# Four weight splits moved from the start of either attention: three ahead of the third score round, one to the output projection

## The diff under test

In both engines' programs the call `split_until(c + 8 + RING)` at the end of "attproj" is taken out, and `split_until(c + 7 + RING)` is put between the first two rounds and the third round of the first pair's scores and exponentials. Before "attproj" ends, chunks up to c + 10 are thus split, and chunk c + 11 at the first `split_until` of "project". ScalarE and VectorE keep at all other places what they did.

```diff
@@ ScalarE, attproj
                     split_until(c + 4 + RING)
-                    pair_exp(st["a"] // 2, 0, (0, 1, 2))
+                    pair_exp(st["a"] // 2, 0, (0, 1))
+                    split_until(c + 7 + RING)
+                    pair_exp(st["a"] // 2, 0, (2,))
                     act.wait_ge(chunk_used, c + 8)
                     F(VB[:, 2:4, 512:1024], PS[(g + 1) % 2][:, 2:4, :], ACT.Copy).then_inc(v_half, 1)
-                    split_until(c + 8 + RING)
@@ VectorE, attproj
                     split_until(c + 4 + RING)
-                    pair_scores(st["a"] // 2, 0, st["fox"], g + 2, (0, 1, 2))
+                    pair_scores(st["a"] // 2, 0, st["fox"], g + 2, (0, 1))
+                    split_until(c + 7 + RING)
+                    pair_scores(st["a"] // 2, 0, st["fox"], g + 2, (2,))
                     dve.wait_ge(chunk_used, c + 8)
                     nc.vector.tensor_copy(VB[:, 0:2, 512:1024], PS[(g + 1) % 2][:, 0:2, :]).then_inc(v_half, 1)
                     dve.wait_ge(v_half, 2 if st["fox"] else 4)
                     dve.sem_inc(bank_free, 1)
-                    split_until(c + 8 + RING)
```

## The program it belongs to

```python
def fox_attention(h, w_in, b_f, q_gain, k_gain, w_o):
    proj = h @ w_in
    q, k, v, f_logit = jnp.split(proj, [d_, 2 * d_, 3 * d_], axis=-1)
    q = rms_norm(q..., q_gain) * (FOX_HEAD_DIM ** -0.5)
    k = rms_norm(k..., k_gain)
    cum_f = jnp.cumsum(jax.nn.log_sigmoid(f_logit + b_f), axis=1)
    # per block of 128 queries
    s = q @ k^T + cum_f[queries] - cum_f[keys], masked causally
    outs.append(softmax(s) @ v)
    return o @ w_o

def hybrid_attention_mixer(x, w_in, w_out, ...):
    proj = x @ w_in                       # qa, ka, va, qb, kb, vb
    oa = dilated_mixture_attention(qa, ka, va, slopes[:A_HEADS])
    ob = differential_attention(qb, kb, vb, slopes[A_HEADS:], lam)
    return concatenate([oa, rms_norm_2(ob, b_sub_norm) * (1.0 - lam_init)]) @ w_out
```

## Where the time went without the edit

| | |
|---|---|
| median of 3 runs | 3075.47 us |
| profiled execution | 3076.29 us, its span 3074.5 us |
| TensorE matmul busy | 2987.9 us (97%) |
| VectorE busy | 1638.1 us (53%) |
| ScalarE busy | 1129.1 us (37%) |
| GpSimd busy | 159.2 us (5%) |
| one split on ScalarE (L453) | 1056 ns, 501 of them |
| one split on VectorE (L776) | 1232 ns, 501 of them |
| L1303 matmuls in the last value group, from start to start | 0.227 us |
| window 1342 to 1352 us (first attention begins) | TensorE busy 3.05 us, VectorE 9.00, ScalarE 7.15, GpSimd 6.78; clock 0.68, DMA share 0.80 |
| window 1352 to 1440 us | TensorE busy 86.71 us, clock 0.98, DMA share 0.32 |
| window 1976 to 1986 us (second attention begins) | TensorE busy 2.41 us, VectorE 9.56, ScalarE 5.77, GpSimd 0.00; clock 0.73, DMA share 0.78 |
| window 1986 to 2050 us | TensorE busy 57.04 us of 64, clock 0.94, DMA share 0.29 |

### One profiled run, no edit

One profiled execution on the slowest core, in us unless ns is written; L12 is line 12 of the kernel. 1 busy time (PEld: TensorE's weight loads), 2 busy tenths in 40 slices (PEclk: granted clock), 3 DMA queues, 4 the chain that ended last, 5 costly groups with the idle time before them and its releaser, 6 DMA issues. The chain is left out here.

```text
span 3074.5 us, 35940 instructions
## 1 busy us (share of the span) xinstructions
PE 2987.9 (97%) x13700; PEld 2432.8 (79%) x13700; DVE 1638.1 (53%) x2165; ACT 1129.1 (37%) x1509; POOL 159.2 (5%) x305
## 2 busy tenths in 40 slices
PE   6999989999999999999999999899999999999999
PEld 5888868888788887867888878667888877788887
DVE  7645556544554336865433347655635558655453
ACT  4322233322332224554432234454423336443241
POOL 0100001100010000031000000020000003000000
PEclk8999989999999999999999999999999999999999
DMA  7645515645263322342222222322232322232322
GB/s 276 233 157 180 188 50 193 203 137 173 93 226 104 98 100 73 111 155 86 89 96 96 96 83 84 135 85 85 89 105 90 106 83 83 77 101 96 96 95 70
DMA packets 100225, 366.82 MB, mean 119 GB/s; under 512 B 11088, under 2 KB 11520, under 8 KB 100112
## 3 DMA queue, kind: packets, MB, share of 16 engines
q1 hardware_dynamic: 76944, 277.08, 27.6%
q0 software_dynamic: 23168, 88.17, 8.6%
HBM read 363.03 MB, written 2.18 MB: 119 GB/s over the span
## 5 line engine op out<-in xcount | busy, mean ns | idle before, releaser
L776 DVE TENSOR_TENSOR wl<-raw,wh 128x1024 fp32r<-128x1024 f32 x501 | 613.1, 1232 | 1059.7 <-ACT wh L453 1058.6
L453 ACT ACTIVATE wh<-raw 128x1024 fp32r<-128x1024 f32 x501 | 524.4, 1056 | 1249.3 <-PE PS L1303 1201.6
L1303 PE MATMUL PS<-HH,wh 128*128 128x512 f32 x2484 | 969.9, 390 | 13.5 <-issue 6.0
L1303 PE MATMUL PS<-HL,wh 128*128 128x512 f32 x2484 | 968.7, 390 | 0.0
L1303 PE MATMUL PS<-HH,wl 128*128 128x512 f32 x2484 | 968.3, 390 | 0.0
L1303 PEld LDWEIGHTS PS<-HH,wh 128*128 128x128 f32 x2484 | 467.7, 188 | 113.6 <-issue 6.4
L1303 PEld LDWEIGHTS PS<-HH,wl 128*128 128x128 f32 x2484 | 467.7, 188 | 97.6
L1303 PEld LDWEIGHTS PS<-HL,wh 128*128 128x128 f32 x2484 | 467.8, 188 | 97.1
L1303 PE MATMUL PS<-AH,wh 128*128 128x512 f32 x848 | 331.1, 390 | 4.8 <-DVEq L1229 3.2
L1303 PE MATMUL PS<-AL,wh 128*128 128x512 f32 x848 | 330.8, 390 | 0.0
L1303 PE MATMUL PS<-AH,wl 128*128 128x512 f32 x848 | 330.8, 390 | 0.0
(11 more groups left out here) (239 smaller groups left out, 2792.0 us busy)
## 6 DMA issues: line engine op xcount, KB each, us to landing
raw<-in_stream SPq DMA_DIRECT2D x501, 512.0 KB, 3.4
acc<-in_stream POOLq DMA_DIRECT2D x86, 512.0 KB, 4.8
piece<-in_stream POOLq DMA_DIRECT2D x42, 512.0 KB, 4.7
arena<-in_stream SPq DMA_DIRECT2D x16, 512.0 KB, 11.6
TBa<-negcum POOLq DMA_DIRECT2D x8, 640.0 KB, 5.4
TBa<-in_alibi POOLq DMA_DIRECT2D x8, 640.0 KB, 4.8
TBb<-negcum POOLq DMA_DIRECT2D x4, 640.0 KB, 4.5
piece<-negcum POOLq DMA_DIRECT2D x4, 640.0 KB, 5.6
```

The costliest lines, as they stand in the source:

```text
L453: F(wh[:, r, :], raw[:, r, :], ACT.Copy).then_inc(hi_done, 1)
L776: TT(wl[:, r, :], raw[:, r, :], wh[:, r, :].bitcast(F32), ALU.subtract).then_inc(lo_done, 1)
L1303: mm = MM(PS[g % 2][:, j, :], l, x, start=(first and i == 0), stop=(last and i == 2))
```

## Timing with the edit

New time over old: 0.9958, so close to no change.

The kernel with the change takes 3061.98 us (median of 6 runs, 3061.45 to 3065.46), the kernel before in the same comparison 3075.59 us (3073.83 to 3076.88). The ratio is 0.9958, with a 95% interval of 0.9945 to 0.9971: 13.6 us faster.

What follows compares the result with a forecast made beforehand. TensorE, busy for 97% of the span, was taken to pace the kernel. About 11.2 us saved at the two attentions' hand-overs (6.1 less some 0.2, plus 5.3) took 3075.5 to 3064.3 us, range 3060.5 to 3067.5.

Steps and rivals of the forecast that it cites:

- The splits set the wait, split by split: At both attentions' starts, VectorE's four splits between value copy and second pair's scores keep TensorE idle; 6.1 and 5.3 us.
- The 0.2 us that I took off the first: At the first attention, some 0.2 of the 6.1 us may stay as waiting for the scores' matmuls.
- The first pair's third score round isn't held back: Three splits moved into VectorE's 9.84 us of idle time end at about 1336.8, ahead of the scores at 1337.93.
- My strongest case against the gain: Third split late, third round held back, earlier attention waits for GpSimd's tables: 3077 us; slower by over 0.2% given 0.02.
- The fourth split is free at the output projection: At the output projection's start, six half-chunks (16 us) pass before the fourth split is read, so it costs nothing.
- The clock: the term that was mis-sized: Shorter idle time may spare a little of the clock's drop (0.68 granted in 1342 to 1352); only the range's lower side.
- GpSimd's tables have microseconds to spare: GpSimd's bias tables for the third pair were said to have some microseconds to spare.
- the weight loads move away from these tables: With the splits moved, the weight loads move away from GpSimd's third-pair bias tables; no size given.

## Review

### Why the prediction was right, and where a term was too small

**The main cause.** The change makes the kernel 13.6 us faster (3061.98 against 3075.59 us) because VectorE no longer runs four weight splits between its value copy and the second pair's scores, for which TensorE was waiting. TensorE's wait, from its matmuls for the second pair's first two rounds of scores to those for that pair's third round, fell from 8.95 to 3.12 us at the first attention and from 8.17 to 3.12 us at the second: 10.88 us of the 14.69 by which the attentions became shorter in the traces. The other 3.81 us came behind the wait, up to the output projection: 2.35 us at the first attention, shown below to be TensorE's clock, and 1.46 at the second, where the granted clock points to the same cause but the runs show it only in part.

**The splits set the wait, split by split: right.** I forecast 5.9 and 5.3 us, together 11.2, from VectorE's timeline; the waits became shorter by 5.83 and 5.05. The 0.2 us that I took off the first for VectorE's own remaining wait I forgot at the second: there VectorE still idles for 0.26 us after its copy. With the fourth split alone moved to the output projection (3072.96 us against 3076.5) they shrank by 1.40 and 1.14 us, and with three moved but the fourth left after the copy (3066.16 us) by 4.19 and 3.41, three times as much. So, for the wait, no single split or weight load was the costly one. With three of ScalarE's copies alone moved ahead and VectorE's four subtractions left after its value copy, the waits shrank by 0.88 and 0.62 us only (3074.4 us, not to be told from no change by time): it is VectorE's half that TensorE paid for.

**The first pair's third score round isn't held back: right.** I worked out that the last of the three splits moved into VectorE's idle time ahead of that round ends at 1336.8 us, before the scores come. It ended at 1336.68, and VectorE then idled for another 0.97 us; VectorE starts on the scores 0.73 us after the start of their matmuls in both kernels (1337.20 to 1337.93, and 1336.91 to 1337.64). My strongest case against the gain, 3077 us, began with a delay here and didn't come about.

**The fourth split is free at the output projection: right.** VectorE had been idle for 5.59 us in front of its first split there, and the time from that projection to the second attention is 560.01 us before and 560.11 us after.

**The clock: the term that was mis-sized.** I had seen the granted clock of 0.68 around the idle time, and put its recovery at "a little", in the range's lower side and not in the sum. In TensorE's timeline it was to be seen: 20 transposes took 4.53 us right after the idle time and 2.40 us in the next pair. Before, the clock from 1349.7 to 1357 was 0.57, most of it at 1.2 GHz, after an idle time of 6.95 us; with the change the idle time is 1.12 us, and the clock is 1.00, the 2.4 GHz level. That was worth 2.35 us at the first attention. Filling the idle time of the kernel before with 24 matmuls that nothing reads, with the wait left at 8.96 us, brought the same 2.35 us there (that kernel as a whole: 3073.98 us against 3076.5, not to be told from no change), so it is the idle time that cost them. The cost isn't in proportion to the idle time: with 5.55 us of it the stretch was 1.09 us shorter than with 6.95, with 2.77 us only 1.28. At the second attention the pass from the third round to the first value matmul shrank by 1.20 us (8.55 to 7.35), at a clock of 0.80 instead of 0.51, and 0.26 us followed later; the filler brought 0.86 us of this pass. With 3.81 added to the waits the sum is 14.69 us; some 0.4 us was lost outside the attentions, and 14.3 is the difference of the spans. That the range held the result is in part luck: its lower bound lay 3.8 us under the forecast, but I hadn't worked that distance out from any row. The mechanism fits the Trainium skill, page "TensorE: Matmul & The Clock Gate", section "What's actually happening": the array's clock is gated between 1.2 and 2.4 GHz by how busy it has lately been. The windows at 0.57 and 1.00 agree with it.

**GpSimd's tables have microseconds to spare: right, but partly by luck.** GpSimd loads and masks the bias tables of each pair. The third pair's two tables were ready at 1344.92 and 1346.58 us, and VectorE turned to them at 1348.44 and 1349.14: 3.5 and 2.6 us to spare, though the first is needed 8.5 us earlier than before. The masks themselves had become faster, which I hadn't counted on. GpSimd's timeline before:

```profile
1343.49 5.13 POOL L413 TENSOR_TENSOR TBb<-TBb,maskf 128x128 f32<-128x128 f32 x4 [3.39 <-DMA TBb<-negcum]
1348.58 1.69 POOL L413 TENSOR_TENSOR piece<-piece,maskf 128x128 f32<-128x128 f32 x4
```

And after:

```profile
1343.22 1.70 POOL L413 TENSOR_TENSOR TBb<-TBb,maskf 128x128 f32<-128x128 f32 x4 [3.42 <-DMA TBb<-negcum]
1344.88 1.70 POOL L413 TENSOR_TENSOR piece<-piece,maskf 128x128 f32<-128x128 f32 x4
```

Had the first four masks still taken 5.13 us, the second table would have been ready at about 1350.0 (an estimate, 1346.58 + 5.13 - 1.70), 0.9 us after VectorE turned to it. I had also said that the weight loads move away from these tables. That changed nothing for them: GpSimd waited 3.39 us for the first to land before and 3.42 after.

### What to carry to other kernels

Work that prepares a later stage belongs in the idle time that the engine has while TensorE is still busy, not behind the last hand-over, where TensorE waits for every microsecond of it; find the place by the engine's idle time ahead of the row, and check that the last piece can be done before the next work arrives. When a change removes several microseconds of TensorE's idle time, price the clock too: compare the same pass of matmuls right after the idle time and in the next pair, and take the difference as the most that can come back. In the kernel before, the time from a pair's third score round to its first matmul on `rz` is 7.79 us right after the idle time (1349.74 to 1357.53) and 4.90 in the next pair (1360.70 to 1365.60), so 2.9 at the first attention; 2.35 came. With 2.77 us of idle time left, only 1.28 came. The filler kept the clock up where it stood, but in the one execution that was profiled a deeper dip came later, by itself or through the filler; so look at the granted clock of the whole stage and not only at the place that was mended.

### What the runs showed of the hardware that was not expected

- GpSimd's four masking adds took 5.13 us while VectorE ran four subtractions with two operands in SBUF, and 1.70 us when it ran none. In the kernels of the experiments it was 2.04 us with one subtraction left after the value copy, 4.15 us with three, and 4.22 us with four of which the first was over when the adds began; each time they ended 0.3 to 1.5 us after the last subtraction. VectorE's four splits took 5.41 us with GpSimd's adds beside them (first attention) and 4.63 without (second). This agrees with the Trainium skill, page "SBUF — State Buffer", section "Who interferes with whom", by which a VectorE instruction with two SBUF inputs contends with a GpSimd instruction that reads SBUF, as its second input comes through the read interface that the two engines share.
- The clock can fall some way after the idle time. With 2.77 us of idle time the next four matmuls still took 0.70 us, as at full clock, while the 20 transposes behind them took 3.64 us instead of 2.40; with 5.55 us the four already took 1.23 us and the transposes 3.69, with 6.95 us 1.23 and 4.53.
- In the second attention the clock dips some 20 to 50 us after its start without a long idle time: no idle time of TensorE there is over 1.7 us, and two neighbouring windows of 8 us show 0.88 and 0.91 in the kernel before, 0.94 and 0.85 with the change, and 0.94 and 0.64 with the filler. The time from that attention's first value matmul to the output projection, which no edit touches, was 62.76, 62.50 and 64.71 us in these three. What sets where the dips fall was not tried.
